# A float32 up-projection in column tiles of 32, in a hybrid decoder layer on 8 cores

## Chip, cores and metric

The kernel runs on one Trainium2 chip, on 8 NeuronCores at once. The time is the device time of the slowest core, in microseconds. Each core has a TensorE (PE in the profile; PEld is its weight load), a VectorE (DVE), a ScalarE (ACT), a GpSimd (POOL), a SyncE (SP) that issues most of the transfers, and sixteen DMA engines.

## What is computed

One layer of a decoder on x of 512 positions by 1024 channels, all in float32:

```python
h = rms_norm(x, norm_mix_g)
# q, k, v of attention, q, k, v, o, i, f of the mLSTM and two gates: h @ w_in
merged = sigmoid(g_a) * (attention @ w_branch_attn) + sigmoid(g_m) * (mlstm @ w_branch_mlstm)
x = x + merged @ w_out
h2 = rms_norm(x, norm_ffn_g)
u = causal_dwconv(h2 @ w_up, conv_ffn)      # w_up: 1024 x 5632, 3 taps
gate, up = split(u, 2)
x = x + (silu(gate) * up) @ w_down          # w_down: 2816 x 1024
out = rms_norm(x, norm_final_g)
```

The change concerns h2 @ w_up and what stands around it.

## The kernel before

Every core computes 64 positions of the output. For these it needs 66 rows of x2 (the residual stream after attention), since the convolution of the last part looks back two positions; the number 66 is called NQ. Nothing is exchanged between cores, so each reads all weights, 63 loads of 1 MB. A load is a tile of 128 partitions by 2048 float32 values: four blocks of 128 rows by 512 columns. Loads 30 to 51 are w_up: 11 units (UP u) of 512 columns (256 gate, 256 up), two halves of 512 input channels each. Loads 52 to 62 are w_down (DN c).

All engines walk the same list, ORDER, and each does its share of every item; semaphores tie them together. Around the change the list reads OUT(0,0), mrgT(1), OUT(1,0), OUT(0,1), x2T(0), OUT(1,1), x2T(1), then UP(0,0), UP(1,0), UP(0,1), UP(1,1), from unit 2 on UP(u,0), UP(u,1), uT(u-2), and then DN with the last two uT items between.

Products with float32 accuracy are made of three products of reduced float32 values (float32r). Each weight tile is split: ScalarE writes the high part w_hi (L627, split_hi), and VectorE (L525) or GpSimd (L610, for the tiles in BY_POOL) writes w_lo, the rest, over the raw tile. The lists UPPER_AT and LOWER_AT say before which item of ORDER each split is made. The activations are split as well, into h2_hi and h2_lo. project() then multiplies hi by hi and hi by lo (L1316, L1317) and lo by hi (L1321): twelve matmuls in one half, in which 66 columns of activations stand in the array and 512 columns of weights move.

The result of a unit has 66 positions on the partitions. ScalarE scales it by rstd2, the reciprocal root of the norm, while it copies it to u_sb (L813); TensorE transposes it in four pieces (uT, L1328), so that channels lie on the partitions. Then come the three taps of the convolution (ScalarE L822, VectorE L1248), SiLU (L831) and the product with the up part (L1257), which gives glu. DN (L1544) multiplies glu with the raw weights in plain float32, in two column tiles of 64.

The raw tiles lie in slots. deal() gives each load a slot and names the load whose use frees it; SyncE issues the loads in order and waits for that use. There are 11 such slots in the second half of the kernel, and six buffers hi_slots for the high parts (N_HI = 4, and the two of x_win). In the middle of the second half a load therefore waits for the load 11 places ahead of it to be used. A small product early in the kernel, gates_if (L1395), is also in plain float32, with weights standing in column tiles of 32 and 512 columns moving. The product mscore (L1488) has 128 standing and 66 moving columns, pv (L1458) has 66 standing and 64 moving; both are plain float32.

```python
SPLIT = LOAD_AT[("DN", 0, 0)]        # loads below it are split
hi_of, hi_freed_by = deal(SPLIT, N_HI, ...)
slot_of, freed_by = deal(len(LOADS), n_base, more, ...)   # n_base is 5
```

Of the kernel before, what the change touches and what calls it, by code (L numbers as in the profile page):

```python
# [64 lines left out]
OUT_SPLIT = 320  # L65
UP_BANKS = 6, 7, 0, 1
LEAD, LATE_LEAD = 4, 6
# [29 lines left out]
for _t in range(AH // 2):  # L97
# [8 lines left out]
    if _t >= 2:  # L106
        ORDER += [("pv", 2 * _t - 4), ("pv", 2 * _t - 3)]
ORDER += [("probT", AH - 2), ("pv", AH - 4), ("probT", AH - 1), ("pv", AH - 3), ("pv", AH - 2), ("pv", AH - 1), ("atT",),
          ("GA", 1, 1), ("BA", 0), ("BM", 1), ("mrgT", 0), ("BA", 1), ("OUT", 0, 0), ("mrgT", 1), ("OUT", 1, 0),
          ("OUT", 0, 1), ("x2T", 0), ("OUT", 1, 1), ("x2T", 1), ("UP", 0, 0), ("UP", 1, 0), ("UP", 0, 1), ("UP", 1, 1)]  # L110
for _u in range(2, NU):
    ORDER += [("UP", _u, 0), ("UP", _u, 1), ("uT", _u - 2)]
ORDER += [("DN", 0), ("uT", NU - 2), ("DN", 1), ("uT", NU - 1)] + [("DN", _c) for _c in range(2, NU)]
ORDER += [("SUM",)]
# [27 lines left out]
USED = [LOAD_AT[load] for item in ORDER for load in loads_of(item)]  # L142
SPLIT = LOAD_AT[("DN", 0, 0)]

# [11 lines left out]
def glu_late(item):  # L156

    if item[0] == "uT":
        return item[1]
    if item == ("DN", 2):  # L160
        return NU
    return -1
# [7 lines left out]

BY_POOL = [4, 7, 8, 10, 13, 14, 16, 18, 28, 31, 33, 44, 48, 49, 51]
BY_VECTOR = [n for n in range(SPLIT) if n not in BY_POOL]


UPPER_AT = [10, 12, 14, 15, 17, 19, 26, 37, 37, 37, 39, 39, 42, 44, 50, 52, 58, 58, 61, 62, 66, 70, 82, 85, 87,
            89, 89, 94, 97, 97, 97, 100, 100, 101, 103, 103, 105, 106, 106, 106, 107, 109, 109, 111, 111, 113,
            115, 116]
LOWER_AT = [1, 15, 19, 24, 24, 27, 28, 42, 43, 50, 51, 51, 55, 57, 67, 67, 67, 73, 75, 78, 80, 89, 91, 92, 96,
            96, 97, 101, 101, 104, 104, 104, 104, 104, 105, 106, 108, 108, 108, 108, 109, 113, 114, 116, 119,
            126, 126, 130]  # L180

# [16 lines left out]
def plan_banks():  # L198
# [3 lines left out]
    def use(tag, bank):  # L202
        at[tag] = (bank, uses[bank])
        uses[bank] += 1
# [13 lines left out]
    for item in ORDER:  # L218
        name = item[0]
        attended |= name == "BA"  # L220
        if name == "kv":
            done = item[1] == SUBS - 1
            if item[1] % 8 < 4:
                first_key = KV[item[1] // 8] == "KM" and item[1] % 4 == 0
                use((KV[item[1] // 8], item[1] % 4), SWAP_BANK if first_key else item[1] % 4)
        elif name == "pv":
            if item[1] == 0:
                use(("attn",), 7)
        elif name == "UP":
            if item[2] == 0:  # L230
                use(item[:2], UP_BANKS[(item[1] - NU) % 4])
        elif name == "uT":
            use(item, 2 + item[1] % 4)
        elif name in ("GA", "GM", "OUT") and item[2]:
            del under_way[item[:2]]
        elif name == "DN":
            if item[1] == 0:
                use(("DN",), 6)
        elif name == "SUM":
            use(item, 7)  # L240
            use(("SUM2",), 3)
        elif done:

            use(item[:2], next_bank(8 if attended else 7))
            if name in ("GA", "GM", "OUT"):
                under_way[item[:2]] = at[item[:2]][0]
        else:
            use(item, 4 + turn % 3)
            turn += 1
# [14 lines left out]
def build(nc, xT, x_tok, x_own_in, params, g_final, w_if, key_mask, valid, w, out):  # L264
    plan = plan_banks()
    ctx = ExitStack()
    with ctx:
# [12 lines left out]
        def small(name, shape, dt=F32):  # L280
            n = 4 if dt != BF16 else 2
            for s in shape[1:]:
# [33 lines left out]
        mT_hi, mT_lo = (place(n, [P, KT, NQ], F32R, at_m + SLOT + 2 * i * TR) for i, n in enumerate(("mT_hi", "mT_lo")))  # L316
        h2_hi, h2_lo = (place(n, [P, KT, NQ], F32R, at_m + SLOT + (4 + 2 * i) * TR)
                        for i, n in enumerate(("h2_hi", "h2_lo")))
        x2_own = place("x2_own", [P, BW], F32, at_m)
# [9 lines left out]
        at_p = region(4 * WIN * 4)  # L329
        u_sb = [place(f"u_sb{i}", [NQ, BW], F32, a) for i, a in enumerate((at_u, at_u + BW * 4, at_r + D * 4))]  # L330
        prob = place("prob", [NQ, 4, WIN], F32, at_p)
# [56 lines left out]
        slot_at = [region(SLOT) for _ in range(n_base)] + [at_h + i * SLOT for i in range(H_SLOTS)]  # L388
        slot_at += [at_o, at_s + 2 * TR, at_p]
        slots = [place(f"w_slot{i}", [P, CHUNK], F32, a) for i, a in enumerate(slot_at)]  # L390

        lo_slots = [place(f"w_lo{i}", [P, CHUNK], F32R, a) for i, a in enumerate(slot_at)]

        def deal(count, at_first, more, lent={}):
# [4 lines left out]
            for n in range(count):  # L399
# [15 lines left out]
                VALUES + n_base + 3: halves[1],  # L415
                VALUES + n_base + 7: [(n_base + H_SLOTS + s, MLSTM_DONE) for s in range(2)]}
        slot_of, freed_by = deal(len(LOADS), n_base, more, {early: LOAD_AT[("GM", 0, 0)]})

        ps = ctx.enter_context(nc.psum_tensor("ps", [P, 8, 512], F32))

        def sem(name):
# [30 lines left out]
        mrg_ready, m_hi_ready = sem("mrg_ready"), sem("m_hi_ready")  # L452
        x2_in, x2_ready, x2_sq, ss2_ready, h32_ready, h2_hi_ready, h2_lo_ready, rstd2_ready = (
            sem("x2_in"), sem("x2_ready"), sem("x2_sq"), sem("ss2_ready"), sem("h32_ready"), sem("h2_hi_ready"),
            sem("h2_lo_ready"), sem("rstd2_ready"))
        glu_tap, glu_acc, glu_silu, act_ready = sem("glu_tap"), sem("glu_acc"), sem("glu_silu"), sem("act_ready")
# [24 lines left out]
        def gated(v):  # L481

            return ps[:, plan[("uT", v)][0], 4 * NQ:4 * NQ + 2 * OWN].rearrange("p (a c) -> p a c", a=2)

# [129 lines left out]
        def _(act):  # L614
# [48 lines left out]
            def consume(item):  # L663
# [129 lines left out]
                if name == "x2T":  # L793
                    u = item[1]
                    act.wait_ge(h32_ready, u + 1)
                    act.activation(h2_hi[:, 4 * u:4 * u + 4, :], T(tag, 4, NQ), ACT.Copy).then_inc(h2_hi_ready, 1)
                    if u == 1:
                        for n in range(2):
                            act.activation(sqx[:, n, :], x2[:, n * BW:(n + 1) * BW], ACT.Square,
                                           accum_out=nrm[0:NQ, 0, n:n + 1]).then_inc(x2_sq, 1)  # L800
# [5 lines left out]
                if name == "UP" and item[2]:  # L806
                    u = item[1]
                    wait_full(act, tag)
                    if u == 0:
                        act.wait_ge(rstd2_ready, 1)  # L810
                    if u >= 3:
                        wait_full(act, ("uT", u - 3))
                    act.activation(u_sb[u % 3][:, :], B(tag)[0:NQ, :], ACT.Copy, scale=rstd2).then_inc(freesem(tag), 1)  # L813
                if name == "uT":

                    u = item[1]
                    wait_full(act, tag)
                    if u >= 2:
# [36 lines left out]
        def _(dve):  # L855
# [170 lines left out]
            def consume(item):  # L1026
# [184 lines left out]
                if name == "x2T":  # L1211
                    u = item[1]
                    wait_full(dve, tag)
                    dve.tensor_tensor(T(tag, 4, NQ), T(tag, 4, NQ),
                                      par[:, PAR_G2 + 4 * u:PAR_G2 + 4 * u + 4].unsqueeze(2).to_broadcast([P, 4, NQ]),
                                      ALU.mult).then_inc(h32_ready, 1)
                    dve.wait_ge(h2_hi_ready, u + 1)
                    dve.tensor_tensor(h2_lo[:, 4 * u:4 * u + 4, :], T(tag, 4, NQ), h2_hi[:, 4 * u:4 * u + 4, :].bitcast(F32),
                                      ALU.subtract).then_inc(h2_lo_ready, 1)
                    dve.wait_ge(h2_lo_ready, u + 1)  # L1220
                    dve.nop().then_inc(freesem(tag), 1)
                if item == ("UP", 0, 0):
# [12 lines left out]
                    link(dve.tensor_scalar(t, y, y, v, ALU.mult, ALU.mult))  # L1235
                    dve.tensor_scalar(rstd2, t, 1.5, y, ALU.add, ALU.mult).then_inc(rstd2_ready, 1)
                late = glu_late(item)
                if 0 <= late - 1 < NU:

                    dve.wait_ge(glu_acc, late)  # L1240
                if name == "uT":

# [10 lines left out]
                if 0 <= late - 1 < NU:  # L1253
# [5 lines left out]
                    dve.wait_ge(act_ready, v + 1)  # L1259
                    dve.nop().then_inc(freesem(("uT", v)), 1)  # L1260
                if item == ("DN", 0):
# [27 lines left out]
        def _(pe):  # L1289
# [94 lines left out]
            for item in ORDER:  # L1384
# [138 lines left out]
                if name == "UP":  # L1523
                    half = item[2]
                    pe.wait_ge(h2_hi_ready, half + 1)
                    project(tag, item, NQ, lambda k: h2_hi[:, KC * half + k, :], lambda k: h2_lo[:, KC * half + k, :],
                            half == 0, half == 1, lambda: (x2_transposes(1) if item == ("UP", 0, 0) else None,
                                                           pe.wait_ge(h2_lo_ready, half + 1)))
                if name == "uT":
                    wait_freed(pe, ("UP", item[1]))  # L1530
                    transposes(tag, u_sb[item[1] % 3], NQ)
                if name == "DN":
# [95 lines left out]
```

## Time and profile before

| | us |
|---|---|
| median of 3 runs | 292.67 (292.29 to 292.68) |
| the profiled execution, its own time | 290.51 |
| its span on the slowest core (core 2) | 289.0 |
| spans of the other cores | 285.2 to 288.5 |
| TensorE busy on core 2 | 270.1 (93%) |
| VectorE, ScalarE, GpSimd busy | 200.3, 180.9, 86.7 |
| read from memory | 71.48 MB, 248 GB/s over the span |

The span is the time from the first to the last instruction of a core. A share of busy time is an average over stages of different kinds; what sets the end of a stage is read from the waits in it. Matmuls are pipelined: the duration of one overlaps the next, and how often they start says more.

### The profile page before, as it was taken

What the parts mean: (1) busy time and instruction counts of PE and PEld (TensorE: products, weight loads), DVE (VectorE), ACT (ScalarE), POOL (GpSimd) and SP (SyncE); (2) the same over time, 40 slices, a digit from 0 to 9 for tenths busy, and PEclk for the clock granted to TensorE, in tenths of its full rate; (3) what the DMA queues carried; (4) which work ended last, traced back from release to release, by engine and by line L of the source; (5) the groups of instructions that cost most, each with busy time, mean ns of one, the idle gap of its engine ahead of it and who ended that gap; (6) DMA issues with size and microseconds to landing.
All of it is one profiled execution on the core that took longest, in us unless ns stands there. A gap on an engine that the chain in (4) does not pass through costs nothing.

```text
span 289.0 us, 4501 instructions; the slowest of 8 cores (285.2 to 289.0 us)
## 1 busy us (share of the span) xinstructions
PE 270.1 (93%) x1327; PEld 180.3 (62%) x1327; DVE 200.3 (69%) x355; ACT 180.9 (63%) x261; POOL 86.7 (30%) x46
## 2 busy tenths in 40 slices
PE   4698989999899989999999999999999999999990
PEld 4484865787578868778655685656566665663320
DVE  0567785988867477555659899866699996675503
ACT  2547689546243586726589878438999699735401
POOL 1000008059006000784230002864400438950000
PEclk9699999999869999999999999999999999999997
DMA  6999991277820421199499999999999999999931
GB/s 89 278 310 361 308 341 35 122 277 214 296 87 0 145 86 62 29 310 312 168 315 291 336 333 337 297 378 335 330 331 330 386 330 323 339 337 344 341 126 36
DMA packets 11830, 72.29 MB, mean 250 GB/s; under 512 B 1365, under 2 KB 1621, under 8 KB 3743
## 3 DMA queue, kind: packets, MB, share of 16 engines
q1 hardware_dynamic: 11583, 71.73, 75.5%
q10 hardware_dynamic: 224, 0.28, 0.3%
q8 instruction: 11, 0.18, 0.3%
q14 instruction: 12, 0.10, 0.1%
HBM read 71.48 MB, written 0.26 MB: 248 GB/s over the span
## 4 chain that ended last, share of the span: by engine, by line
PE 60%; DVE 15%; DMA 11%; issue 6%; SPq 3%; ACT 3%; DVEq 1%; ACTq 0%
PE ps L1321 12%; PE ps L1316 12%; PE ps L1317 12%; DMA w_slot<-w 11%; PE ps L1291 5%; PE ps L1292 5%; PE ps L1293 5%; DVE w_lo L525 2%; PE ps L1328 2%; DVE cacc L1049 2%; SPq L546 2%; ACT ps L708 1%; PE ps L1502 1%; PE ps L1488 1%; PE ps L1443 1%
## 5 line engine op out<-in xcount | busy, mean ns | idle before, releaser
L610 POOL TENSOR_TENSOR w_lo<-w_slot,w_hi 128x1024 fp32r<-128x1024 f32 x30 | 83.1, 2801 | 128.8 <-ACT w_hi L627 128.8
L627 ACT ACTIVATE w_hi<-w_slot 128x2048 fp32r<-128x2048 f32 x51 | 96.3, 1917 | 26.8 <-DMA w_slot<-w 15.0
L525 DVE TENSOR_TENSOR w_lo<-w_slot,w_hi 128x2048 fp32r<-128x2048 f32 x36 | 83.1, 2331 | 4.7 <-ACT w_hi L627 2.5
L1316 PE MATMUL ps<-w_hi,h_hi 128*66 128x512 f32 x136 | 53.9, 397 | 0.1
L1317 PE MATMUL ps<-w_lo,h_hi 128*66 128x512 f32 x136 | 53.6, 394 | 0.0
L1321 PE MATMUL ps<-w_hi,h_lo 128*66 128x512 f32 x136 | 37.0, 394 | 0.0
L1291 PE MATMUL ps<-hT_hi,w_hi 128*128 128x512 f32 x64 | 26.7, 417 | 1.2 <-DVE w_lo L525 1.2
L1316 PEld LDWEIGHTS ps<-w_hi,h_hi 128*66 128x66 f32 x136 | 18.6, 136 | 12.7 <-issue 1.4
L1292 PE MATMUL ps<-hT_lo,w_hi 128*128 128x512 f32 x64 | 26.4, 412 | 0.0
L1321 PEld LDWEIGHTS ps<-w_hi,h_lo 128*66 128x66 f32 x136 | 18.4, 137 | 12.6
L1293 PE MATMUL ps<-hT_hi,w_lo 128*128 128x512 f32 x64 | 26.2, 410 | 0.0
L1248 DVE SCALAR_TENSOR_TENSOR cv<-ps,par,cv 128x64 f32<-128x64 f32 x88 | 18.9, 277 | 10.2 <-ACT cv L822 8.9
L1317 PEld LDWEIGHTS ps<-w_lo,h_hi 128*66 128x66 f32 x136 | 18.6, 137 | 11.5
L1291 PE MATMUL ps<-w_hi,hT_hi 128*128 128x512 f32 x48 | 19.4, 405 | 2.2 <-DVE w_lo L525 1.3
L1544 PE MATMUL ps<-w_slot,glu 128*64 128x512 f32 x88 | 19.8, 596 | 0.3 <-DMA w_slot<-w 0.3
L1292 PE MATMUL ps<-w_lo,hT_hi 128*128 128x512 f32 x48 | 18.8, 392 | 0.0
L1293 PE MATMUL ps<-w_hi,hT_lo 128*128 128x512 f32 x48 | 18.7, 390 | 0.0
L822 ACT ACTIVATE cv<-ps,par 128x64 f32<-128x64 f32 x44 | 10.2, 316 | 11.9 <-DVE glu L1257 11.9
L1291 PEld LDWEIGHTS ps<-hT_hi,w_hi 128*128 128x128 f32 x64 | 12.8, 200 | 4.5 <-issue 1.6
L1293 PEld LDWEIGHTS ps<-hT_hi,w_lo 128*128 128x128 f32 x64 | 12.7, 199 | 2.9
L1292 PEld LDWEIGHTS ps<-hT_lo,w_hi 128*128 128x128 f32 x64 | 12.8, 199 | 2.8
L1544 PEld LDWEIGHTS ps<-w_slot,glu 128*64 128x64 f32 x88 | 6.0, 136 | 11.5 <-issue 11.3
(258 smaller groups left out, 376.7 us busy)
## 6 DMA issues: line engine op xcount, KB each, us to landing
w_slot<-w SPq DMA_DIRECT2D x62, 1024.0 KB, 14.6
xt<-x_tok SPq DMA_DIRECT2D x4, 512.0 KB, 16.5
x_win<-xT SPq DMA_DIRECT2D x4, 256.0 KB, 7.3
w_slot<-w SPq DMA_DIRECT2D x4, 256.0 KB, 8.1
x_win<-xT SPq DMA_DIRECT2D x1, 1024.0 KB, 10.4
x_own<-x_own SPq DMA_DIRECT2D x1, 264.0 KB
x<-x_own SPq DMA_DIRECT2D x1, 264.0 KB
gF<-g_final SPq DMA_DIRECT2D x2, 128.0 KB, 11.4
```

The source lines that it names most:

```text
L525: eng.tensor_tensor(lo(n), raw(n), hi(n).bitcast(F32), ALU.subtract).then_inc(done, 1)
L610: ins = pool.tensor_tensor(lo(n)[:, cols], raw(n)[:, cols], hi(n)[:, cols].bitcast(F32), ALU.subtract)
L627: act.activation(hi(n), raw(n), ACT.Copy).then_inc(hi_ready, 1)
L822: ins = act.activation(cv[:, u % 2, t, :], T(tag, 4, NQ)[:, t, HALO:], ACT.Copy, scale=par[:, c:c + 1])
L1248: ins = dve.scalar_tensor_tensor(cv[:, u % 2, t, :], T(tag, 4, NQ)[:, t, HALO - sh:NQ - sh], par[:, c:c + 1], cv[:, u % 2, t, :], ALU.mult ...
L1291: pe.matmul(dst, l_hi, r_hi, start=start, stop=False)
L1292: pe.matmul(dst, l_hi, r_lo, start=False, stop=False)
L1293: return pe.matmul(dst, l_lo, r_hi, start=False, stop=stop)
L1316: pe.matmul(dst, hi(k), wh[:, k, :], start=first and k == 0, stop=False)
L1317: pe.matmul(dst, hi(k), wl[:, k, :], start=False, stop=False)
L1321: ins = pe.matmul(dst, lo(k), wh[:, k, :], start=False, stop=last and k == KC - 1)
L1544: ins = pe.matmul(B(("DN",))[OWN * n:OWN * n + OWN, :], glu[:, 2 * c + j, :], wv[:, 2 * j + n, :], start=c == 0 and j == 0, stop=c == NU - ...
```

## The change

The up-projection is done in plain float32, without a split. The weights stand in the array and the 66 columns of h2 move. Each block of 128 by 128 weights is cut into four column tiles of 32, each writing its 32 PSUM partitions. The result has channels on the partitions already, so the four transposes of each unit (uT) and the copy u_sb go. The scale rstd2 differs along the free dimension then: a new item rstd2, a small matmul, spreads it over all partitions, VectorE copies it to rstd2F and multiplies each unit by it in PSUM (u_scaled). SPLIT ends the splits ahead of UP, so 22 tiles need none; the six high buffers become raw slots, one each for loads 35, 37, 39, 41, 43 and 45. The units of UP go round six banks of PSUM (UP_BANKS), where they had four, beside four for uT. For an h2 in one piece VectorE writes the product with the norm's weights straight to SBUF.

```diff
-UP_BANKS = 6, 7, 0, 1
+UP_BANKS = 2, 3, 4, 5, 0, 1
+UP_TILE = 32
@@
-          ("OUT", 0, 1), ("x2T", 0), ("OUT", 1, 1), ("x2T", 1), ("UP", 0, 0), ("UP", 1, 0), ("UP", 0, 1), ("UP", 1, 1)]
+          ("OUT", 0, 1), ("x2T", 0), ("OUT", 1, 1), ("x2T", 1), ("UP", 0, 0), ("UP", 1, 0), ("UP", 0, 1), ("rstd2",), ("UP", 1, 1)]
 for _u in range(2, NU):
-    ORDER += [("UP", _u, 0), ("UP", _u, 1), ("uT", _u - 2)]
-ORDER += [("DN", 0), ("uT", NU - 2), ("DN", 1), ("uT", NU - 1)] + [("DN", _c) for _c in range(2, NU)]
+    ORDER += [("UP", _u, 0), ("UP", _u, 1)]
+ORDER += [("DN", _c) for _c in range(NU)]
@@
-SPLIT = LOAD_AT[("DN", 0, 0)]
+SPLIT = LOAD_AT[("UP", 0, 0)]
@@
-BY_POOL = [4, 7, 8, 10, 13, 14, 16, 18, 28, 31, 33, 44, 48, 49, 51]
+BY_POOL = [4, 7, 8, 10, 13, 14, 16, 18, 28]
@@
+        n_raw = len(slot_at)
+        slot_at += hi_at
@@
+        last_split = {hi_of[n]: n for n in range(SPLIT)}
+        for more_at, (s, n) in enumerate(sorted(last_split.items(), key=lambda use: use[1])):
+            more[SPLIT + N_HI + 1 + 2 * more_at] = [(n_raw + s, n)]
@@ scalar
                 if name == "UP" and item[2]:
+
                     u = item[1]
-                    wait_full(act, tag)
-                    if u == 0:
-                        act.wait_ge(rstd2_ready, 1)
-                    if u >= 3:
-                        wait_full(act, ("uT", u - 3))
-                    act.activation(u_sb[u % 3][:, :], B(tag)[0:NQ, :], ACT.Copy, scale=rstd2).then_inc(freesem(tag), 1)
-                if name == "uT":
-
-                    u = item[1]
-                    wait_full(act, tag)
+                    act.wait_ge(u_scaled, u + 1)
@@ vector
+                if name == "UP" and item[2]:
+                    u = item[1]
+                    if u == 0:
+                        wait_full(dve, ("rstd2",))
+                        dve.tensor_copy(rstd2F[:, :], B(("rstd2",))[:, 0:NQ]).then_inc(freesem(("rstd2",)), 1)
+                        wait_freed(dve, ("rstd2",))
+                    wait_full(dve, tag)
+                    dve.tensor_tensor(T(tag, 4, NQ), T(tag, 4, NQ), rstd2F[:, :].unsqueeze(1).to_broadcast([P, 4, NQ]),
+                                      ALU.mult).then_inc(u_scaled, 1)
@@ tensor
                 if name == "UP":
                     half = item[2]
-                    pe.wait_ge(h2_hi_ready, half + 1)
-                    project(tag, item, NQ, lambda k: h2_hi[:, KC * half + k, :], lambda k: h2_lo[:, KC * half + k, :],
-                            half == 0, half == 1, lambda: (x2_transposes(1) if item == ("UP", 0, 0) else None,
-                                                           pe.wait_ge(h2_lo_ready, half + 1)))
-                if name == "uT":
-                    wait_freed(pe, ("UP", item[1]))
-                    transposes(tag, u_sb[item[1] % 3], NQ)
+                    load = LOAD_AT[item]
+                    if half == 0:
+                        wait_bank(pe, tag)
+                    if item == ("UP", 0, 0):
+                        x2_transposes(1)
+                    pe.wait_ge(h2_ready, half + 1)
+                    pe.wait_ge(w_loaded[slot_of[load]], loads_into(load))
+                    wv = blocks(raw(load))
+                    for t in range(4):
+                        for k in range(KC):
+                            for at in range(0, P, UP_TILE):
+                                c = t * P + at
+                                ins = pe.matmul(T(tag, 4, NQ)[at:at + UP_TILE, t, :], wv[:, k, c:c + UP_TILE],
+                                                h2[:, KC * half + k, :], start=half == 0 and t == 0 and k == 0,
+                                                stop=half == 1 and t == 3 and k == KC - 1)
+                    ins.then_inc(fullsem(tag) if half else half_used, 1)
```

## Rows read from the trace of the kernel before

**Rows 1.** Cores: span, mean granted TensorE clock.
```profile
core 2: 289.0 us, clock 0.970
core 7: 288.5 us, clock 0.986
```

**Rows 2.** Stretches of core 2: busy us (instructions) by engine, clock, DMA share, GB/s.
```profile
138.00:144.00 6.00, 6.00 (x30) 3.67 (x29) 4.15 (x9) 3.58 (x4) 1.51 (x1) 1.00 0.32 117
144.00:150.00 6.00, 6.00 (x30) 3.51 (x32) 3.43 (x6) 5.09 (x8) 3.27 (x2) 1.00 1.02 317
...
204.00:260.00 56.00, 55.86 (x266) 33.57 (x265) 46.08 (x79) 46.62 (x66) 24.69 (x9) 1.00 1.00 339
...
270.00:276.00 6.00, 6.00 (x30) 2.00 (x28) 2.21 (x10) 2.22 (x6) 0.00 (x0) 1.00 0.97 344
276.00:282.00 6.00, 5.37 (x25) 1.46 (x20) 0.25 (x1) 0.00 (x0) 0.00 (x0) 1.00 0.14 57
```

**Rows 3.** The chain of waits that ended last, core 2: start, us, what.
```profile
257.10 0.92 PE ps L1321 x4
259.85 0.94 PE ps L1321 x4
260.85 18.72 DMA w_slot<-w
279.70 1.95 PE ps L1544 x8
```

**Rows 4.** The page's costliest groups, DN's matmuls: busy, mean ns, idle before.
```profile
L1544 PE MATMUL ps<-w_slot,glu 128*64 128x512 f32 x88 | 19.8, 596 | 0.3 <-DMA w_slot<-w 0.3
```

**Rows 5.** A stretch of core 7, columns as in rows 2.
```profile
277.00:278.00 1.00, 1.00 (x8) 0.33 (x6) 0.00 (x0) 0.00 (x0) 0.00 (x0) 1.00 0.00 0
```

**Rows 6.** Timeline of TensorE on core 7: start, us, instruction.
```profile
277.96 3.17 PE L1544 MATMUL ps<-w_slot,glu 128*64 128x512 f32 x14
```

**Rows 7.** Groups by line and shape, core 2, 201 to 261 us.
```profile
L627 ACT ACTIVATE w_hi<-w_slot 128x2048 fp32r<-128x2048 f32 x18 | 33.7, 1916 | 0.7 <-DMA w_slot<-w 0.6
...
L525 DVE TENSOR_TENSOR w_lo<-w_slot,w_hi 128x2048 fp32r<-128x2048 f32 x14 | 32.5, 2367 | 1.6 <-ACT w_hi L627 1.0 <-DVE glu L1257 0.5
...
L1248 DVE SCALAR_TENSOR_TENSOR cv<-ps,par,cv 128x64 f32<-128x64 f32 x57 | 12.3, 277 | 6.9 <-ACT cv L822 6.0 <-DVE cv L1248 0.2
```

**Rows 8.** One line's instructions, L1395: ns min/median/max, starts, forms.
```profile
L1395 PEld LDWEIGHTS ps<-x_win,wif x16: 106/110/110, 23.9 to 24.8; 128*32 128x32 f32 x16
L1395 PE MATMUL ps<-x_win,wif x16: 592/592/617, 23.9 to 25.2; 128*32 128x512 f32 x16
```

**Rows 9.** Timeline of TensorE on core 2, at the products pv and mscore.
```profile
161.10 1.12 PE L1458 MATMUL ps<-va,probT 128*66 128x64 f32 x16
162.03 0.43 PE L1316 MATMUL ps<-w_hi,h_hi 128*66 128x512 f32 x1
...
107.93 1.00 PE L1488 MATMUL ps<-qmT,kmT 128*128 128x66 f32 x8
108.73 0.48 PE L1291 MATMUL ps<-w_hi,hT_hi 128*128 128x512 f32 x1
```

**Rows 10.** Stretches of 20 ns, L1395's matmuls on core 2: us, busy (matmuls), clock, DMA.
```profile
23.86:23.88 0.02, 0.01 (x1) 1.00 2.07 819
23.88:23.90 0.02, 0.02 (x4) 1.00 0.99 410
```

**Rows 11.** Timeline of core 2 at x2 and its transposes.
```profile
197.21 0.69 DVE L1207 SCALAR_TENSOR_TENSOR x<-ps,x 66x512 f32<-66x512 f32 x1 [0.39 <-PE ps L1321]
...
198.80 0.41 PE L1328 MATMUL ps<-ident,x 66*128 66x66 f32 x4
```

**Rows 12.** The page's DMA queues: packets, MB, share of 16 engines.
```profile
q8 instruction: 11, 0.18, 0.3%
```

**Rows 13.** Stretches of 2 us on core 2, columns as in rows 2.
```profile
76.00:78.00 2.00, 0.92 (x7) 0.75 (x7) 1.56 (x4) 1.69 (x3) 0.00 (x0) 0.79 1.14 397
78.00:80.00 2.00, 2.00 (x5) 1.60 (x6) 1.79 (x3) 0.20 (x2) 0.00 (x0) 0.50 0.92 287
```

More of the change, by code:

```diff
@@ L156, in glu_late @@
 def glu_late(item):
-    if item[0] == "uT":
+    if item[0] == "UP" and item[2]:
         return item[1]
@@ L166 @@
 FIRST_HALF, VALUES = LOAD_AT[(KV[-1], 0, 0)], LOAD_AT[(KV[-1], 0, 1)]
-BY_POOL = [4, 7, 8, 10, 13, 14, 16, 18, 28, 31, 33, 44, 48, 49, 51]
+BY_POOL = [4, 7, 8, 10, 13, 14, 16, 18, 28]
 BY_VECTOR = [n for n in range(SPLIT) if n not in BY_POOL]
[L175 to L180, printed above, removed]
+UPPER_AT = [10, 12, 14, 15, 17, 19, 26, 37, 37, 37, 39, 39, 42, 44, 50, 52, 58, 58, 61, 62, 66, 70, 82, 85, 87, 89]
+LOWER_AT = [1, 15, 19, 24, 24, 27, 28, 42, 43, 50, 51, 51, 55, 57, 67, 67, 67, 73, 75, 78, 80, 89, 91, 92, 96, 96]
 def tiles_at(place, at):
@@ L230, in plan_banks @@
             if item[2] == 0:
-                use(item[:2], UP_BANKS[(item[1] - NU) % 4])
-        elif name == "uT":
-            use(item, 2 + item[1] % 4)
+                use(item[:2], UP_BANKS[item[1] % len(UP_BANKS)])
+        elif name == "rstd2":
+            use(item, 7)
         elif name in ("GA", "GM", "OUT") and item[2]:
@@ L316, in build @@
         mT_hi, mT_lo = (place(n, [P, KT, NQ], F32R, at_m + SLOT + 2 * i * TR) for i, n in enumerate(("mT_hi", "mT_lo")))
-        h2_hi, h2_lo = (place(n, [P, KT, NQ], F32R, at_m + SLOT + (4 + 2 * i) * TR)
-                        for i, n in enumerate(("h2_hi", "h2_lo")))
+        h2 = place("h2", [P, KT, NQ], F32, at_m + SLOT + 4 * TR)
         x2_own = place("x2_own", [P, BW], F32, at_m)
@@ L329, in build @@
         at_p = region(4 * WIN * 4)
-        u_sb = [place(f"u_sb{i}", [NQ, BW], F32, a) for i, a in enumerate((at_u, at_u + BW * 4, at_r + D * 4))]
+        rstd2F = place("rstd2F", [P, NQ], F32, at_u)
         prob = place("prob", [NQ, 4, WIN], F32, at_p)
@@ L452, in build @@
         mrg_ready, m_hi_ready = sem("mrg_ready"), sem("m_hi_ready")
-        x2_in, x2_ready, x2_sq, ss2_ready, h32_ready, h2_hi_ready, h2_lo_ready, rstd2_ready = (
-            sem("x2_in"), sem("x2_ready"), sem("x2_sq"), sem("ss2_ready"), sem("h32_ready"), sem("h2_hi_ready"),
-            sem("h2_lo_ready"), sem("rstd2_ready"))
+        x2_in, x2_ready, x2_sq, ss2_ready, h2_ready, u_scaled, rstd2_ready = (
+            sem("x2_in"), sem("x2_ready"), sem("x2_sq"), sem("ss2_ready"), sem("h2_ready"),
+            sem("u_scaled"), sem("rstd2_ready"))
         glu_tap, glu_acc, glu_silu, act_ready = sem("glu_tap"), sem("glu_acc"), sem("glu_silu"), sem("act_ready")
@@ L481, in gated @@
         def gated(v):
-            return ps[:, plan[("uT", v)][0], 4 * NQ:4 * NQ + 2 * OWN].rearrange("p (a c) -> p a c", a=2)
+            return ps[:, plan[("UP", v)][0], 4 * NQ:4 * NQ + 2 * OWN].rearrange("p (a c) -> p a c", a=2)
         def fullsem(tag):
@@ L794, in consume @@
                     u = item[1]
-                    act.wait_ge(h32_ready, u + 1)
-                    act.activation(h2_hi[:, 4 * u:4 * u + 4, :], T(tag, 4, NQ), ACT.Copy).then_inc(h2_hi_ready, 1)
                     if u == 1:
                         for n in range(2):
+                            act.wait_ge(x2_ready, n + 1)
                             act.activation(sqx[:, n, :], x2[:, n * BW:(n + 1) * BW], ACT.Square,
@@ L1213, in consume @@
                     wait_full(dve, tag)
-                    dve.tensor_tensor(T(tag, 4, NQ), T(tag, 4, NQ),
+                    dve.tensor_tensor(h2[:, 4 * u:4 * u + 4, :], T(tag, 4, NQ),
                                       par[:, PAR_G2 + 4 * u:PAR_G2 + 4 * u + 4].unsqueeze(2).to_broadcast([P, 4, NQ]),
[L1216 to L1220, printed above, removed]
+                                      ALU.mult).then_inc(h2_ready, 1)
+                    dve.wait_ge(h2_ready, u + 1)
                     dve.nop().then_inc(freesem(tag), 1)
@@ L1240, in consume @@
                     dve.wait_ge(glu_acc, late)
-                if name == "uT":
+                if name == "UP" and item[2]:
                     u = item[1]
@@ L1259, in consume @@
                     dve.wait_ge(act_ready, v + 1)
-                    dve.nop().then_inc(freesem(("uT", v)), 1)
+                    dve.nop().then_inc(freesem(("UP", v)), 1)
                 if item == ("DN", 0):
@@ L1524, in _ @@
                     half = item[2]
-                    pe.wait_ge(h2_hi_ready, half + 1)
-                    project(tag, item, NQ, lambda k: h2_hi[:, KC * half + k, :], lambda k: h2_lo[:, KC * half + k, :],
-                            half == 0, half == 1, lambda: (x2_transposes(1) if item == ("UP", 0, 0) else None,
-                                                           pe.wait_ge(h2_lo_ready, half + 1)))
-                if name == "uT":
-                    wait_freed(pe, ("UP", item[1]))
-                    transposes(tag, u_sb[item[1] % 3], NQ)
+                    load = LOAD_AT[item]
[14 more added lines that the diff above has]
+                    ins.then_inc(fullsem(tag) if half else half_used, 1)
+                if name == "rstd2":
+                    wait_bank(pe, tag)
+                    pe.wait_ge(rstd2_ready, 1)
+                    pe.matmul(B(tag)[:, 0:NQ], rstd2.to_broadcast([NQ, P]), ident[0:NQ, 0:NQ], start=True,
+                              stop=True).then_inc(fullsem(tag), 1)
                 if name == "DN":
```

## Prediction

> **What bounds the kernel now.** I read the spans of the cores first, then the stretches of core 2 (the slowest), then the chain of waits back from its end, then the end of core 7, and last the instructions of the up-projection. The profiled execution is 290.51 us by its own time, its slowest span 289.0 us on core 2, core 7 just behind with 288.5 [rows 1]; 1.5 us lie around the span. The median of the runs shown is 292.67, 2.2 us above the profiled one; I work out a difference on the profiled execution and add it to the median.
>
> The stretches show two things at once [rows 2]. TensorE is busy all the time from 120 us on, at the full granted clock. The transfers have a last hole at 138 to 144 us (share 0.32), and from 144 us until about 276 us all sixteen DMA engines are busy: 1.00 at 339 GB/s through the whole up-projection. One load is 1.049 MB, so a load lands every 3.09 us. In that stretch more buffers cannot bring a byte earlier: the queue is never empty, the last load is issued at 260.85 and lands 18.72 us later, behind some six others [rows 3].
>
> The chain of waits shows how close the two limits are. One half of a UP unit takes TensorE 259.85 - 257.10 = 2.75 us, and after UP the DN matmuls run back to back until the last load: it lands at 279.57 and its eight records start at 279.70 [rows 3]. TensorE waited 0.3 us in all for the loads of DN [rows 4]. So on core 2 both limits fall together and the transfer is a hair later. On core 7 TensorE is the later one: its last transfer is over by 277.0, its DN matmuls end at 277.96 + 3.17 = 281.13 [rows 5, 6].
>
> **What goes.** ScalarE's split w_hi (18 in 201 to 261 us, 1.92 us each), VectorE's w_lo (14, 2.37 us), GpSimd's part, the four transposes per unit with their ScalarE copy u_sb, and the twelve 512-column matmuls per half [rows 7]. None of the three engines is what TensorE or the transfers wait for there, so their time is worth nothing by itself. What I cost at nothing hides under the 3.09 us per load.
>
> **What comes.** Per half 64 float32 matmuls, and a float32 matmul shows as two records of each kind: the 8 gates_if matmuls of L1395 are 16 loads and 16 matmuls [rows 8]. So 128 weight loads of 32 columns and 128 matmuls of 66 columns, where there were 12 and 12. Nothing in the trace has this shape, so I bound it.
> - Below: L1458 (66 columns standing, 64 moving, whole array) starts 16 records in 162.03 - 161.10 = 0.93 us, 58 ns each [rows 9]. L1395, in column tiles of 32, has one record under way in one 20 ns stretch and four in the next [rows 10]: four tiles run side by side. If four share the 58 ns, a half costs 128 x 58 / 4 = 1.86 us.
> - Above: no overlap, 128 x 58 ns = 7.4 us.
> - The same product without tiles would be 32 records of the L1488 kind: (108.73 - 107.93) / 8 = 100 ns, 3.2 us [rows 9].
>
> The point that decides: UP can start when the second half of x2 is written (197.21 + 0.69 = 197.90) and transposed (0.41 us), at 198.3 [rows 11]. That order is new: before, the first matmuls of UP stood ahead of these transposes; now TensorE has nothing from 197.2 us on, when the last OUT bank is full, until the x2 half is there, about 0.7 us inside its slack. DN began at 260.8. 22 halves fit if each takes under (260.8 - 198.3) / 22 = 2.84 us. I take 1.86, because the tiled row is the nearest in kind.
>
> With 1.86 us per half TensorE works off the loads that are in, and then every load sets the pace. VectorE has per unit eight taps of 0.28 us [rows 7], one 264-column multiplication (about 0.4) and the gate product (0.3), some 3.3 us in a unit of 6.2; ScalarE has less. Six banks for UP, each held until the gate product one unit later, do not bind. The extra buffers free the issue of loads 36 and later by up to six places, which changes the length of the queue and not its rate. The x2_own moves go out behind a later load, still some 30 us before they are used. Loads and splits ahead of UP stay the same.
>
> **Instruction blocks.** The queue called instruction took 11 packets, 0.18 MB, 0.3% of sixteen engines' span [rows 12]: 13.9 us, 1.26 us each. I take it for TensorE's program: 2654 records over 11 packets, 241 a packet. The change adds 22 x 256 = 5632 records and takes away 22 x 24 + 88 = 616, so 21 more blocks, 26 us of one DMA engine or 1.6 us of all sixteen, in a stretch in which all are full. Bounds: 0 (if they displace nothing) to 1.6 us spread evenly.
>
> **Sum, if the transfers decide.** Core 2: the last chunk of DN still starts when the load lands: 0. Core 7: TensorE could end at 277.0 + 0.1 + 1.95 = 279.1 instead of 281.13: -2.0. Which core is last, and whether it is like 2 or like 7, changes from execution to execution, so -2.0 to 0, middle -1.0. Blocks 0 to +1.6, middle +0.8. Together -0.2: 292.5 us, between 290.7 and 294.3. That is no change.
>
> **The rivals.**
> 1. *Transfers get quicker* with three engines no longer reading and writing the buffers. In the DN stretch, where the splits are over, the rate is 344 instead of 339 GB/s at a share of 0.97 [rows 2]. If the (279.6 - 198.3) / 3.09 = 26 loads still to land at the start of UP gained 2% of their 81 us, that would be -1.6 us more: 290.9. Against it: the two rates differ by less than neighbouring stretches do. Chance 0.10.
> 2. *The clock falls.* TensorE would now be idle 1.2 us of every 3.1. At 76 to 78 us it was busy 0.92 of 2 us and the granted clock went from full to half, 2.4 to 1.2 GHz, and stayed there in the next rows with TensorE busy throughout [rows 13]. In UP that is repaid (3.7 us per half, then a busy engine gets its clock back), but if the last chunk of DN falls into it, 1.95 us become about 3.8: 294.4. Against it: other gaps of that size did not bring it down. Chance 0.09. The Trainium skill (TensorE: Matmul & The Clock Gate, HAM oscillation) tells of just this pattern, short bursts with waits for DMA between; the rows here show it once.
> 3. *The blocks fall on one DMA engine* and every load waits for it. Core 2's eleven blocks went with an end in which the engines trailed off over about 3 us [rows 2, 3], so at most 0.27 us of lag a block; 21 make +5.7: 298. Chance 0.07.
> 4. *TensorE cannot be fed*, the rival on the slower side. 256 records in under 2.84 us is one every 11 ns, sustained; L1458 shows one per 29 ns, and L1395's burst is too short to say what the sequencer can keep up. From 11 ns on it decides. At the middle of the two bounds, 3.7 us per half, UP grows by 22 x (3.7 - 2.84) = 19 us: 311. Chance 0.11. At the upper bound, 7.4 us, it grows by 100: 393. Chance 0.09. The Trainium skill (TensorE: Matmul & The Clock Gate, Wait — 56ns, not 53.3ns?) says that starts of matmuls never come closer than about 25 ns, and about 62 ns where the sequencer's own code handles each; by the first, an estimate, a half is 3.2 us and the time 300, by the second 7.9 us and 404. The trace disagrees for a short tiled burst: four records were under way within 40 ns.
>
> **How the numbers follow.** Transfers decide: 0.54, of which, by where in 290.7 to 294.3 it falls, 0.22 faster, 0.17 same and 0.15 slower (0.2%, 0.6 us, is about what a measurement tells from nothing). Rival 1 adds 0.10 to faster; rivals 2, 3 and 4 add 0.36 to slower. Faster 0.32, same 0.17, slower 0.51. The likeliest case has its own range, 290.7 to 294.3; the whole has to reach rival 4's middle value, so 290.0 to 311, leaving out its upper bound and the best of rival 1.
>
> **What the profile after would show.** Right: UP matmuls of about 15 ns per record, TensorE waiting for w_slot through UP and DN, DMA share 1.00 until 275 to 279 us, some 30 instruction packets, the last DN chunk starting at the landing. Wrong: TensorE without waits for loads and a DMA share under 1 in UP (rival 4); granted clock 0.5 in the last slices (rival 2); last loads landing later at an unchanged rate (rival 3), or earlier (rival 1).

## The result: 46 us slower, because TensorE's program arrives too slowly

The changed kernel takes 339.04 us (median of 4 runs, 337.98 to 352.55) against 292.48 us (median of 4, 290.7 to 292.68) for the kernel before, run beside it: ratio 1.158, 95% interval 1.150 to 1.166. Executions in which cores ran at a lower granted clock and took longer (339.79 and 352.55 us here, and six of the eight with tiles of 128 below, at 374 to 391 us) are left out of the ratios. Forecast were 292.5 us, range 290.0 to 311.0. The profiled execution is 338.29 us. Its cores (span, mean granted TensorE clock; three of eight):
```profile
core 0: 336.3 us, clock 0.893
core 1: 332.0 us, clock 0.901
core 2: 333.8 us, clock 0.898
```
I read core 2, as before. Stretches of 15 us, columns as in [rows 2]:
```profile
200.00:215.00 15.00, 7.65 (x253) 6.94 (x253) 1.98 (x10) 1.81 (x6) 0.00 (x0) 0.64 0.99 336
...
260.00:275.00 15.00, 8.28 (x362) 7.95 (x365) 2.80 (x11) 1.35 (x7) 0.00 (x0) 0.80 0.57 211
```
TensorE, never idle in [rows 2], now rests half the time, and from 245 us on the transfers run at 0.57 to 0.69 of their engines instead of 1.00: their slots come free too late. So neither limit of before is at work. The groups of L1535, the new matmuls, say what TensorE waits for, and the page's queue line counts the blocks of program, 31 where [rows 12] had 11:
```profile
L1535 PE MATMUL ps<-h,w_slot 128*32 128x66 f32 x2816 | 64.5, 267 | 46.3 <-issue 46.3
L1535 PEld LDWEIGHTS ps<-h,w_slot 128*32 128x32 f32 x2816 | 59.9, 141 | 50.7 <-issue 50.5
...
q8 instruction: 31, 0.51, 0.6%
```
46.3 us of idle time, none of it behind a load, a bank or another engine: "issue" is waiting for nothing that the profile names. The chain of waits (start, us, what) shows its shape, early in UP and late:
```profile
196.11 3.32 PE ps L1535 x210
199.43 3.95 issue
203.38 3.14 PE ps L1535 x127
206.52 3.04 issue
...
216.87 3.75 PE ps L1535 x127
220.62 3.19 issue
...
291.02 2.20 PE ps L1535 x126
293.22 1.34 issue
294.56 2.06 PE ps L1535 x127
...
307.42 19.06 PE ps L1556 x88
326.57 0.70 DVE x L1265
```
Bursts of about 127 matmuls, then a gap, 20 times. With their weight loads 127 matmuls are 254 instructions: one instruction packet each. Within a burst a half takes 2.06 us at full clock; from burst to burst it is 6.2 to 7.3 us while the transfers fill their engines and 3.5 to 4.1 us once they have ended. UP takes 307.42 - 196.11 = 111.3 us, 5.06 a half; DN starts 46.6 us later than the 260.8 of before, and from there to the end of the span it is 26.4 us instead of 28.2, since nothing waits for a load. 46.6 - 1.8 = 44.8 us, the difference of core 2's spans.

### The profile page after: what moved, and what is told of

The parts are those of the page before. It is cut to its first block, busy times and chain, and to the rows that moved or that the text cites. A ratio compares the mean times of both kernels' runs of the same rounds, so it can differ in the third digit from the quotient of the medians.

```text
span 336.3 us, 9351 instructions; the slowest of 8 cores (332.0 to 336.3 us)
## 1 busy us (share of the span) xinstructions
PE 269.1 (80%) x3837; PEld 200.1 (59%) x3837; DVE 167.6 (50%) x349; ACT 134.2 (40%) x226; POOL 54.1 (16%) x34
## 3 DMA queue, kind: packets, MB, share of 16 engines
q1 hardware_dynamic: 11583, 71.73, 63.1%
## 4 chain that ended last, share of the span: by engine, by line
PE 60%; issue 19%; DVE 10%; DMA 5%; ACT 2%; SPq 2%; DVEq 0%; ACTq 0%
PE ps L1535 19%; PE ps L1289 6%; PE ps L1556 6%; PE ps L1290 6%; PE ps L1291 5%; PE ps L1319 5%; PE ps L1314 5%; DMA w_slot<-w 5%; PE ps L1315 4%; DVE cacc L1041 2%; DVE w_lo L526 2%; ACT ps L709 1%; PE ps L1326 1%; PE ps L1500 1%; PE ps L1486 1%
## 5 line engine op out<-in xcount | busy, mean ns | idle before, releaser
L1535 PE MATMUL ps<-h,w_slot 128*32 128x66 f32 x2816 | 62.9, 264 | 47.5 <-issue 47.5
L1535 PEld LDWEIGHTS ps<-h,w_slot 128*32 128x32 f32 x2816 | 58.5, 138 | 51.7 <-issue 51.4
L628 ACT ACTIVATE w_hi<-w_slot 128x2048 fp32r<-128x2048 f32 x29 | 55.1, 1917 | 25.7 <-DMA w_slot<-w 15.1
L611 POOL TENSOR_TENSOR w_lo<-w_slot,w_hi 128x1024 fp32r<-128x1024 f32 x18 | 49.1, 2754 | 91.1 <-ACT w_hi L628 91.1
L526 DVE TENSOR_TENSOR w_lo<-w_slot,w_hi 128x2048 fp32r<-128x2048 f32 x20 | 45.9, 2305 | 3.1 <-ACT w_hi L628 1.4
L1233 DVE TENSOR_TENSOR ps<-ps,rstd2F 128x264 f32<-128x264 f32 x11 | 4.9, 442 | 57.0 <-PE ps L1535 56.9
L1289 PE MATMUL ps<-w_hi,hT_hi 128*128 128x512 f32 x48 | 20.2, 421 | 2.8 <-DVE w_lo L526 1.9
L1314 PE MATMUL ps<-w_hi,h_hi 128*66 128x512 f32 x48 | 19.2, 399 | 0.0
L1315 PE MATMUL ps<-w_lo,h_hi 128*66 128x512 f32 x48 | 19.0, 396 | 0.0
L1289 PEld LDWEIGHTS ps<-w_hi,hT_hi 128*128 128x128 f32 x48 | 9.4, 196 | 6.6 <-issue 4.9
```

What stands on the lines that cost most here:

```text
L526: eng.tensor_tensor(lo(n), raw(n), hi(n).bitcast(F32), ALU.subtract).then_inc(done, 1)
L611: ins = pool.tensor_tensor(lo(n)[:, cols], raw(n)[:, cols], hi(n)[:, cols].bitcast(F32), ALU.subtract)
L628: act.activation(hi(n), raw(n), ACT.Copy).then_inc(hi_ready, 1)
L1289: pe.matmul(dst, l_hi, r_hi, start=start, stop=False)
L1314: pe.matmul(dst, hi(k), wh[:, k, :], start=first and k == 0, stop=False)
L1315: pe.matmul(dst, hi(k), wl[:, k, :], start=False, stop=False)
```

## The experiments

Three theories. **Blocks**: TensorE gets its program in blocks of 256 instructions, asks for the next only when it enters its last one, and the trip takes longer under transfers; so UP costs one trip per 256 instructions. **Price per instruction** (the rival): the sequencer needs a fixed time for each, matmul or weight load, here 5.04 us / 256 = 19.7 ns. **Array**: many small tiles cost time in the array itself. All compare with the kernel before on the same chip; numbers of traces are core 2's where no core is named.

**No transfers under UP.** A load's number from UP 4 on is replaced by one of units 0 to 3, which stay in the buffers; nothing more is loaded (so the products of units 4 to 10 and of DN are of wrong weights).
```
-                sp.dma_start(raw(n), w[n]).then_inc(w_loaded[slot_of[n]], 16)
+                if n < KEPT:
+                    sp.dma_start(raw(n), w[n]).then_inc(w_loaded[slot_of[n]], 16)
```


> The changed kernel (tiles of 32), but the weights of UP units 4 to 10 and of DN are not loaded at all: their matmuls read the eight tiles of units 0 to 3 again, so the output is not the reference's. The DMA engines are nearly idle from about 210 us on. Theory B: a block comes in about 3.5 us instead of 6.5, so a half of units 4 to 10 costs about 3.5 us; UP ends some 30 us earlier, about 305 us. Theory S and T: the price per instruction does not depend on transfers, UP ends as before, DN does too, 335 to 339 us.

Measured: 307.11 us, ratio 1.049 (1.039 to 1.058). The same 5632 instructions, the same bursts, shorter gaps, from the first block on (chain of core 1):
```profile
207.79 0.37 PE ps L1550 x2
208.15 1.28 PE ps L1543 x77
209.44 1.37 issue
210.81 2.17 PE ps L1543 x127
212.98 1.37 issue
214.35 2.09 PE ps L1543 x126
```
On that core UP takes (277.38 - 198.77) / 22 = 3.57 us a half. The instructions had not changed, so a price for each of them can't be the cause; what changed is the traffic beside them.

**16 moving columns instead of 66**, the number of instructions as it was.
```
-    T(tag, 4, NQ)[at:at + UP_TILE, t, :], wv[...], h2[:, KC * half + k, :]
+    T(tag, 4, NQ)[at:at + UP_TILE, t, 0:16], wv[...], h2[:, KC * half + k, 0:16]
```


> The changed kernel with 16 moving columns instead of 66 in each tiled matmul (the other 50 tokens' up-projection is left out); the number of instructions is unchanged. Block theory: bursts of 127 records get shorter (2.05 us to about 1 us or less), the gaps grow by as much or nearly, 330 to 338 us. Price per instruction: 338. Array theory (many small tiles cost time in the array): the time of UP falls with the columns, 290 to 300.

Measured: 338.48 us, ratio 1.163 (1.157 to 1.169). A quarter of the moving columns, and not a microsecond less. A burst and its gap in the chain, then the stretch of that burst:
```profile
225.76 1.96 PE ps L1535 x127
227.72 4.49 issue
232.21 2.02 PE ps L1535 x114
...
225.80:227.70 1.90, 1.90 (x127) 1.81 (x127) 0.00 (x0) 0.00 (x0) 0.00 (x0) 0.50 0.96 345
```
The burst shrank from 3.75 us to 1.96 us, and the gap grew by as much: the period stays. That drops the array theory. The stretch shows more: granted clock 0.50, and still 15 ns a matmul, as against 16 ns with 66 columns at full clock. I take this for the pace at which the instructions come within a block; UP never ran at full clock with 16 columns, so that the pace is the same at both clocks is argued and not shown. With 66 columns at half clock (3.75 us, above) it is the array that sets 29.5 ns; by that, an estimate, 14.7 at full clock, 1.89 us a half: my 1.86.

**Tiles of 64**: `UP_TILE = 64`, half the instructions.


> The changed kernel with column tiles of 64 instead of 32, nothing else. A half of UP is then 64 loads of weights and 64 matmuls, 128 records instead of 256. Theory B (blocks): TensorE's program comes in blocks of about 256 instructions, the next one is asked for only when the last one is entered, and under full transfers it takes about 6.5 us to come; a half costs half a block, 3.25 us, UP 71 us, in all about 298 us. Theory S (a fixed price per instruction, 5.04 us / 256 = 19.7 ns): a half costs 2.5 us, under the 3.09 us of a load, the transfers decide, about 292 us. Theory T (many small tiles cost in the array itself): bursts would be slower than 16 ns per record pair and no gaps would stand between them.

Measured: 305.25 us, ratio 1.040 (1.033 to 1.048).
```profile
206.30 5.50 PE ps L1535 x126
211.80 1.22 issue
213.02 3.91 PE ps L1535 x120
216.93 2.34 issue
219.27 5.50 PE ps L1535 x117
```
A block now holds two halves and takes 3.9 us to run off (31 ns a matmul) or 5.5 at half clock, yet the period is 6.7 and 6.3 us in these rows. UP takes (272.19 - 195.95) / 11 = 6.93 us per block on core 5, so 3.47 a half. With half the blocks UP is 76 us instead of 111 and not half as long, since here every period is one under transfers, and in the changed kernel the later ones are shorter. A price of 19.7 ns an instruction would have given 2.5 us a half. Both theories forecast too short a time, 298 and 292 us; the block theory had taken 3.25 us a half.

**What in the transfers makes a block late?** The trace lists every packet of the instruction queue, so a period can be cut in three: from the start of a burst to the start of the packet, the packet, from its end to the next burst. Three new variants beside the others, means on core 0 over the bursts that start between 200 and 245 us (5 to 12 of them):
```
                   burst to packet  packet  to next burst  period
changed kernel          4.24         1.19       1.30        6.73 us
tiles of 64             4.55         1.12       1.30        6.97
16 columns              3.87         1.08       1.41        6.36
loads in four           4.43         0.94       1.44        6.81
two in flight           3.84         1.05       1.42        6.31
two queues              4.72         1.03       1.34        7.09
no transfers            1.25         1.10       1.35        3.70
```
Only the first part moves: 3 us more under full transfers. Without transfers the packet starts 1.0 to 1.7 us after the burst does, while the burst still runs; from this I infer that it is asked for near the start of a burst. The means of the first part over the eight cores of the changed kernel lie between 3.6 and 4.5 us, so small differences in this table say little. *Loads in four*: from UP on each load is issued as four of 512 columns, so its packets are 2 KB, not 8 KB.


> The changed kernel (tiles of 32), but every load from UP on is issued as four transfers of 512 columns (2 KB rows) instead of one of 2048 columns (8 KB rows); bytes, slots and order are the same. Theory B with the block waiting in a DMA engine behind a whole load's share (8 rows of 8 KB, about 3 us): the share is now a quarter, the wait falls by about 2 us a block, about 25 blocks, so 290 to 310 us, some 20 to 40 us less than 339, as long as smaller rows do not slow the transfers. Theory S and T: no change, 339 us, or more if transfers slow down.

Measured: 350.05 us, ratio 1.196 (1.189 to 1.203). The wait did not shrink; the kernel got 11 us slower, with 316 instead of 339 GB/s between 200 and 244 us. *Two in flight*: the queue waits until load n-2 has landed before it issues load n.


> The changed kernel, with the weights of UP and DN never more than two transfers ahead of the last one that landed (the queue waits for load n-2 before it issues load n). Block theory, in its form 'the packet with the next block of TensorE's instructions waits behind the transfers already queued on its engine' (after: 10.6 us from a load's issue to its landing, so three to four loads in flight): with two in flight the packet starts about 2 us after it is asked for instead of 4, the period of a full block falls from 6.5 - 7 us to about 5, time about 315 to 325 us. Block theory in its form 'the packet waits a fixed share of the engine however long the queue is': 335 to 340. Price per instruction in the sequencer: no change, 338 (never below 335).

Measured: 341.31 us, ratio 1.173 (1.169 to 1.177); 0.4 us off the wait, at 315 GB/s, so the engines were also less full. *Two queues*: ten loads go through ScalarE's queue.


> The changed kernel with every other load from the twelfth after the first of UP on issued by ScalarE's queue instead of SyncE's, so that two rings hold weights beside the ring of the instruction blocks. Block theory with a turn for each ring that has work: the packet's wait behind one ring's turn is 3 us (start of the burst to start of the packet 4.2 us with full transfers, 1.25 us without); behind two it is 6 us, periods near 9.5 us while both are full, time 345 to 360 us. Block theory in the form 'anything that loads the memory or the engines delays the packet alike': periods stay at 6.5 to 7 us, 335 to 342 us. Price per instruction: 338 us.

Measured: 341.28 us, ratio 1.172 (1.167 to 1.176). Packets in the groups of the page's queue line, between 200 and 244 us, first of the changed kernel, then of this one:
```profile
q1 hardware_dynamic: 2162, 14.80, 98.3%
q8 instruction: 7, 0.11, 1.0%
```
```profile
q1 hardware_dynamic: 1410, 9.40, 65.7%
q10 hardware_dynamic: 720, 5.24, 34.0%
q8 instruction: 6, 0.10, 0.9%
```
A third of the bytes went by the other ring (q10), and the wait grew by 0.5 us on core 0, less than the cores of one kernel differ by, and not by 3. So the delay comes with the traffic as such, and neither the length of the queue, nor the size of a packet, nor the number of rings explains its 3 us. The Trainium skill (DMA: Bandwidth & Descriptors, Queues, rings and completion order) says that an engine takes turns between rings and drains some 9 to 17 descriptors of one before it switches. By that alone 2 KB pieces should have cut the wait and a second ring lengthened it; the table shows neither. What it is instead stays open.

**Without the six extra buffers**, the other part of the change left alone.
```
-        for more_at, (s, n) in enumerate(sorted(last_split.items(), ...)):
-            more[SPLIT + N_HI + 1 + 2 * more_at] = [(n_raw + s, n)]
```


> The changed kernel without the six extra raw weight buffers (the other part of the change alone). Block theory: the extra buffers only let the transfers run ahead of TensorE; without them the queue waits for TensorE earlier, the transfers use less than the full rate earlier, and the blocks come sooner in that stretch (3.6 us a period against 6.9), 322 to 338 us. Price per instruction: the buffers change nothing as long as no weight is late, 338 us; if weights are late without them, more than 340 us.

Measured: 335.02 us, ratio 1.150 (1.145 to 1.155) where the changed kernel has 1.158 (1.150 to 1.166): the intervals overlap, so whether it is faster at all stays open. The transfers run less full (share 0.85 and 0.66 in the first two stretches of 15 us from 200 on), and the blocks come sooner there: on core 0 the first part of a period is 2.43 us and the period 5.00. So the buffers are not where the 46 us come from. Between 200 and 245 us on core 0 the wait follows how full the engines are: 1.25 us at a share of 0.04 (no transfers), 2.43 at 0.73 (here), 3.84 at 0.87 (two in flight), 4.24 at 1.01 (the changed kernel).

**The kernel before with empty instructions**, nine behind each UP matmul but the last of a half.


> The kernel before with nine empty instructions behind each matmul of UP but the last of a half (99 more per half, about 123 instructions a half instead of 24; no work is added or left out). Price per instruction (20 ns at most, nine of them 180 ns, under the 214 ns of a matmul): hidden, 292 to 295. Block theory: a half holds 0.48 block, and a block takes 6.5 to 7 us with full transfers, so 3.1 to 3.4 us per half instead of about 2.8, 300 to 308 us, with gaps at the block bounds and about 8 more instruction packets on q8.

Measured: 405.32 us, ratio 1.393 (1.388 to 1.399). Both theories missed. A stretch of 60 us holds 98 matmuls, 0.61 us each:
```profile
205.00:265.00 60.00, 57.18 (x98) 17.55 (x97) 24.04 (x18) 22.22 (x21) 0.00 (x0) 0.50 0.41 146
```
Nine empty instructions take up to 0.61 us, 68 ns each, far from the 8 ns of a weight load or matmul within a burst; at this pace a block lasts 16 us (packets at 207.9, 223.8, 240.0) and its trip is hidden. The run says that instructions don't cost alike, and nothing for or against blocks.

**Tiles of 128**: `UP_TILE = 128`, run twice.


> The changed kernel without column tiles: 128 columns of weights standing, 66 moving, 32 records of each kind a half. Theories B and S both leave the program far from the limit (64 instructions a half, 1.3 to 1.6 us); the array decides with the 100 ns per record of the mscore product: 3.2 us a half, UP 70 us, against 62.5 available, about 299 us, TensorE busy without gaps and the clock full. If instead it stays near 339 us, neither holds.

> The changed kernel with one tile of 128, again, since core 0 was disturbed in the first profile. Undisturbed cores of the first had 704 records of 112 ns each, 3.59 us a half and DN from 273.8 us, span 300 to 305 us: array-bound in both theories, time 302 to 309 us. One block lasts four halves (14.3 us), so no gaps.

Measured: 308.80 us the first time and 305.48 the second; two executions are too few for a ratio. The chain of core 2 in the second, span 302.5 us:
```profile
208.17 67.89 PE ps L1535 x608
276.07 19.06 PE ps L1556 x88
```
No gaps: 112 ns a matmul, 3.57 us a half, 14.3 us a block. Here the array decides, and it needs nearly twice as long for the same product as in narrower tiles (1.95 us a half in tiles of 64).

**Both sizes.** If a half costs the larger of its array time and its share of a 6.9 us block, then 48 matmuls, half of the columns in tiles of 64 and half in 128, should hide the blocks: 0.375 x 6.9 = 2.6 us beside 2.77. First in turn within a half (`UP_TILES = 64, 128, 64, 128`, by t):


> The changed kernel with column tiles of 64 and of 128 in turn in each half: 48 records, 96 instructions a half. Block theory: 0.375 block a half, at 6.9 us a block 2.6 us, and the array needs (1.95 + 3.59) / 2 = 2.77 us (from the bursts of the kernel with tiles of 64 and the steady rate of the one with tiles of 128), so the blocks are hidden behind the array again: UP from 196 to about 258, DN may start when its weights are there as before, 290 to 296 us. If the block's wait can't overlap with the burst as well as that: 3.2 us a half, 300 us.

Measured: 300.51 us, ratio 1.032 (1.028 to 1.036). No gaps, but the matmuls got longer:
```profile
L1536 PE MATMUL ps<-h,w_slot 128*128 128x66 f32 x352 | 48.7, 281 | 0.0
...
L1536 PE MATMUL ps<-h,w_slot 128*64 128x66 f32 x704 | 30.3, 228 | 0.0
```
138 and 43 ns instead of 112 and 31 (a little too much, since the two groups overlap). Then one size per half (`UP_TILES = 64, 128`, by half):


> The changed kernel with tiles of 64 in the first half of each unit and of 128 in the second, so one change of tile size per half instead of four. The kernel with both sizes in turn inside a half took 3.32 us a half with no idle time and the clock at full, 138 ns a record of 128 and 43 ns a record of 64 where the kernels with one size take 112 and 31, which is 0.54 us a half or 136 ns a change of size. If it is the change of size that costs: 2.77 + 0.14 = 2.9 us a half, DN may start at 198 + 64 = 262 us, time 290 to 295 us. If the longer records come from the program blocks (0.375 block a half in both kernels): 3.3 us a half again, 300 us.

Measured: 293.16 us (median of 6) against 291.68: ratio 1.004, 0.999 to 1.008, which I can't tell from the kernel before.
```profile
L1536 PE MATMUL ps<-h,w_slot 128*128 128x66 f32 x352 | 41.6, 276 | 0.0
...
L1536 PE MATMUL ps<-h,w_slot 128*64 128x66 f32 x704 | 22.8, 223 | 0.0
...
L1557 PE MATMUL ps<-w_slot,glu 128*64 128x512 f32 x88 | 19.3, 594 | 0.2 <-DMA w_slot<-w 0.2
```
118 and 32 ns. The two groups overlap at each change of size; together they are busy 63.1 us, 2.87 us a half. And TensorE waits for a load in DN again. The chain ends as in [rows 3], here on core 1, the slowest:
```profile
248.11 31.73 DMA w_slot<-w
279.98 1.95 PE ps L1557 x8
```
With the blocks hidden, this form of the change gives what I had forecast for tiles of 32: three engines relieved, a last load that lands as before, the same time. Its half takes 2.87 us of array time, though, and not 1.86.

## Why the prediction was wrong, step by step

- **The bound of before** (transfers and TensorE level, a load the last thing): right, and it returns when the blocks are hidden (its last load lands at 279.8 us in the last experiment, on core 1, and at 279.57 before, on core 2).
- **A half at 1.86 us of array time**: right in size, by the estimate of 1.89 us above. Bursts at full clock run a half in 2.06 us, 16 ns a matmul.
- **"Instruction blocks": the step that failed.** I counted them well (241 instructions a packet, 21 more, "some 30"; there are 31) and priced them as bytes on the DMA engines, 0 to 1.6 us. The price that counts is TensorE's wait for each: with one block to a half, 46.3 us of idle time over 22 halves, 2.1 us each. [rows 12] with 11 packets over the whole span had every trip hidden behind work, so its price was not in the trace; how close the packets would have to follow one another was: one in 1.86 us, instead of one in 16 to 30 as in UP of the kernel before. For the 21 more packets of the forecast 20 came; the term that stood at 0 to 1.6 us measured 46.3 us.
- **The 2.84 us that decide**: the right test, applied to the wrong quantity. I asked whether matmuls can start every 11 ns, from [rows 9, 10], a burst too short to reach the end of a block.
- **Rival 4** (TensorE cannot be fed, 0.20 in all) is what happened, 5.06 us a half between its 3.7 and 7.4, so 339 between its 311 and 393. Its sign, no waits for loads and a DMA share under 1, is in the profile. Its mechanism, a pace per record, is not: within a block instructions come every 8 ns, and 20 waits make the difference. The Trainium skill (TensorE: Matmul & The Clock Gate, Wait — 56ns, not 53.3ns?) puts the closest starts of matmuls at about 25 ns; side by side in tiles of 32 they came every 15 to 16 ns here.
- A page that I had not weighed bears on it. The Trainium skill (Runtime: NRT & Kernel Launch, Instruction fetch mechanics) says that the sequencer fetches its program itself in blocks of 16 KiB, 256 instructions, while it runs the current one, and that crossing into the next is "mostly hidden". The trace agrees on the size (31, 20 and 14 packets for tiles of 32, 64 and 128: 2816 instructions less are 11 packets less) and on hidden trips in the kernel before; in the changed one it is not hidden: about 3.6 us a block without other transfers, about 6.9 with them.
- **Rival 2** (the clock falls): it did, in UP rather than in DN (0.64 in the first stretch above, 0.50 in many bursts). It lengthens bursts from 2.06 to 3.75 us, and the gap after them shrinks instead, so it costs little. Late in UP short and long periods take turns, and that goes with the transfers and not with the clock. Two periods that follow each other on core 2, columns as in [rows 2]; the one at the lower clock is the shorter:
```profile
262.65:266.57 3.92, 3.40 (x128) 3.24 (x127) 0.64 (x3) 1.10 (x5) 0.00 (x0) 0.63 0.18 48
266.57:272.18 5.61, 2.06 (x127) 1.89 (x128) 1.71 (x9) 0.00 (x0) 0.00 (x0) 1.00 0.92 359
```
- **Rivals 1 and 3** can't be judged in the changed kernel; in the last experiment the transfers are neither quicker nor later than before, though with 17 packets and not 31.
- **VectorE, ScalarE, banks, extra buffers cost nothing**: right as far as it shows. L1233, the new multiplication, takes 0.44 us for the 0.4 I took, and waited almost only for TensorE; whether the buffers cost something once blocks are late stays open.
- **Range**: its upper end was the middle of rival 4's bounds. The cause had both ends named, 311 and 393, and the range stopped at the nearer one.

## What to carry to other kernels

Count the instructions, not only the work. In the runs of this case a stretch in which an engine uses up 256 instructions (128 matmuls with their loads) in less than about 7 us under full transfers, or 3.6 us without, waits for its program, and the profile shows it as "issue" between bursts of 127. Price a tiling by the larger of its array time and its share of a block; here tiles of 64 nearly halve the float32 array time of tiles of 128, and tiles of 64 and 32 double and quadruple the instructions. Choose sizes so that both fit, and change size rarely.

## What the hardware showed that I had not expected

- The trip of a block, counted from the start of a burst: packet after 1.25 us (4.2 us under full transfers), 1.1 us of packet, 1.35 us until TensorE goes on.
- The same float32 product takes 3.57 us in tiles of 128 columns (112 ns each), 1.95 in tiles of 64 (31 ns) and 2.06 in tiles of 32 (16 ns, where the pace of instructions decides).
- Changing tile size costs time: 3.32 us a half with four changes on core 2 ((270.89 - 197.82) / 22), 2.87 with one, 0.15 us a change by this difference.
- 2 KB packets instead of 8 KB cost 7% of the transfer rate here, 316 against 339 GB/s.
